# A third pair of buffers for expert weights, in the place of rows that are parked in DRAM

### What does this kernel compute?

```python
h = rmsnorm(x1, norm2_g)
# 32 experts in 4 groups: softmax picks the group, top 2 of its 8 experts
hid = silu(h @ w_gate[e]) * (h @ w_up[e])      # 1024 -> 256, for each routed token
y   = (hid * combine) @ w_down[e]              # 256 -> 1024
x2  = x1 + sum over the two experts of y
ple = rmsnorm(p @ w_ple, ple_norm_g)
x3  = x2 + ple * sigmoid(x2 @ w_ple_gate)
out = rmsnorm(x3, final_norm_g)
```

### Which lines change?

The first two column blocks of `z` for the four prompt tiles are stored in a DRAM tensor `x1_rows` once all rows are normalised. They become a third pair of buffers for gate and up (numbers 6 and 7); down keeps its two. SyncE loads gate and up two experts ahead instead of one. After the last expert's down matrix it reads x1 back, 2 MB, and then loads the four quarters of w_ple_gate. Since three and two buffers take turns, the loop's body has six experts instead of four; six experts stand before the loop and eight behind it, where it were four and four.

```diff
-NX = 4
-LOOPS = NE // NX
+NX = 6
+LAST = (NE // NX, NE % NX - 1)
...
+        def gate_slot(q):
+
+            return (0, 3, RING)[q % 3]
+
+        def slot(s, of=ring, spilled=z):
+
+            if s < RING:
+                return of[:, s, :].rearrange("p (a n) -> p a n", a=2)
+            return spilled[:, 2 * (s - RING):2 * (s - RING) + 2, 0:2, :].rearrange("p a b n -> p a (b n)")
...
-            def gate_up_in(i, par, gate_read="gu_done"):
-                e = 2 * i + par
-                for s, w3, used_up in ((3 * par, wg3, gate_read), (3 * par + 1, wu3, "gu_done")):
-                    sp.wait_ge(S[used_up], e - 1)
-                    load(s, ring[:, s, :], w3[bass.ds(e, 1), :, :].rearrange("e p n -> (e p) n"))
...
-            with sp.Fori(2, NE // 2) as i:
-                gate_up_in(i, 0)
-                down_in(i - 1, 1)
-                gate_up_in(i, 1)
-                down_in(i, 0)
-            down_in(NE // 2 - 1, 1)
+            def gate_up_part(i, q, m):
+
+                s = gate_slot(q) + m
+                load(s, slot(s), (wg3, wu3)[m][bass.ds(NX * i + q, 1), :, :].rearrange("e p (a n) -> (e p) a n", a=2))
+
+            def gate_up_in(i, q):
+                sp.wait_ge(S["gu_done"], NX * i + q - 2)
+                gate_up_part(i, q, 0)
+                gate_up_part(i, q, 1)
+
+            def down_in(i, q):
+                sp.wait_ge(S["d_done"], NX * i + q - 1)
+                load(down_slot(q), ring[:, down_slot(q), :], wd3[bass.ds(NX * i + q, 1), :, :].rearrange("e p n -> (e p) n"))
+
+            sp.wait_ge(S["h2_done"], TT)
+            for i in range(TT - 1):
+                sp.wait_ge(S["x1_sum"], WO.index((15, i)) + 1)
+                sp.dma_start(x1_d[i * P:(i + 1) * P, :], x1_rows(i)).then_inc(S["x1_out"], 16)
+            sp.wait_ge(S["x1_out"], 16 * (TT - 1))
+            sp.wait_ge(S["x1_sq"], TT)
+            gate_up_part(0, 2, 0)
+            gate_up_part(0, 2, 1)
...
+            for q in range(2, NX):
+                gate_up_in(*after(*after(0, q)))
+                down_in(0, q)
+            with sp.Fori(1, LAST[0]) as i:
+                for q in range(NX):
+                    gate_up_in(*after(*after(i, q)))
+                    down_in(i, q)
+            down_in(LAST[0], 0)
+            down_in(*LAST)
+            sp.wait_ge(S["gu_done"], NE - 2)
+            for i in range(TT - 1):
+                sp.dma_start(x1_rows(i), x1_d[i * P:(i + 1) * P, :]).then_inc(x_in[i], 16)
             for s, read, count in ((0, "gu_done", NE - 1), (1, "gu_done", NE - 1), (3, "gu_done", NE), (2, "d_done", NE - 1)):
                 sp.wait_ge(S[read], count)
                 load(s, slot2(s), gate_weights(s))
```

More of the change, by code:

```diff
@@ L134, in build @@
     h2_d = nc.dram_tensor("h2_rows", (T, D), F32, kind="Internal").ap()
+    x1_d = nc.dram_tensor("x1_rows", (SEQ, D), F32, kind="Internal").ap()
     moe_d = nc.dram_tensor("expert_rows", (2 * T, D), F32, kind="Internal").ap()
@@ L161, in build @@
         scratch = sb("scratch", [P, CT * T])
+        z_r = place("x1_parts", [P, TT, 4, 512])
         z = sb("z", [P, TT, 4, 512])
@@ L329, in pair @@
             return [bank[b], bank[b + 1]]
-        names = """const_in ident_in params_in states_in csum router_in gbc_in pbc_in dn_hi p_in cpar_T
+        names = """const_in ident_in params_in states_in csum router_in gbc_in x1_out dn_hi p_in cpar_T
             xT_ps ab_done stat_done z_done qk_T s_done o_done kvs_done oT_done tail_T
@@ L340, in build @@
             picks_done one_hot idx_done  v_parts k_parts xt_sb sil_done hid_done hT_ev  y_ready zero_x xs_act
-            xs_dve pool_codes ticks first_in x2_low0 out_act ov_load ov_gather ov_cur zs_sum st_sb sg_raw sg_sum
-            ov_hTsb ov_d ov_y ov_out ov_end x2_done x2T_ps x2T_low x2T_high pg_done sg_done x3_done x3_sq
+            xs_dve pool_codes ticks first_in x2_low0 out_act ov_load ov_cur zs_sum st_sb sg_raw sg_sum
+            ov_hTsb ov_d ov_y ov_end x2_done x2T_ps x2T_low x2T_high pg_done sg_done x3_done x3_sq
             x3_rstd out_done h2_out ple_raw high_read w_hi w_lo hlo_sb w_lo_own dn_lo ga_done""".split()
@@ L346, in build @@
         g_ps, g_sb = sem("g_ps"), sem("g_sb")
-        slot_in = [sem(f"slot_in{i}") for i in range(RING)]
+        slot_in = [sem(f"slot_in{i}") for i in range(RING + 2)]
         y_stored = [sem(f"y_stored{i}") for i in range(2)]
@@ L358, in plain @@
         def plain(i, q):
-            return isinstance(i, int) and (i, q) in ((0, 0), (LOOPS - 1, NX - 1))
+            return isinstance(i, int) and (i, q) in ((0, 0), LAST)
         def split_downs(i, q):
@@ L380, in after, with x1_rows @@
             return (i, q + 1) if q < NX - 1 else (i + 1, 0)
+        def x1_rows(i):
+            return z[0:rows(i), i, 0:2, :].rearrange("p a n -> p (a n)")
         def x_rows(i):
@@ L491, in gate_high, with parts, pair_parts, gate_landed @@
             return (cat_r[:, CHUNK:2 * CHUNK], cv_r[:, 0:CHUNK], ring_r[:, 4, :], ring_r[:, 5, :])[c]
-        LOADS = (4, 4, 4, 4, 0, 0)
+        LOADS = (4, 4, 4, 4, 0, 0, 0, 0)
+        GATHERS = -(-NT // len(X))
+        def gate_slot(q):
[4 more added lines that the diff above has]
+            return spilled[:, 2 * (s - RING):2 * (s - RING) + 2, 0:2, :].rearrange("p a b n -> p a (b n)")
+        def parts(s):
+            return slot(s, ring_r, z_r)
+        def pair_parts(s, k):
+            if s < RING:
+                return ring_r[:, s:s + 2, k * FF:(k + 1) * FF]
+            i, at = divmod(k, KT // 2)
+            return z_r[:, i:i + 3:2, at // 2, at % 2 * FF:(at % 2 + 1) * FF]
+        def gate_landed(i, q, m):
+            s = gate_slot(q) + m
+            return slot_in[s], 32 * i + 16 * (q // 3 + LOADS[s] + 1)
+        def down_slot(q):
+            return 2 + 3 * (q % 2)
+        def down_landed(i, q):
+            s = down_slot(q)
+            return slot_in[s], 48 * i + 16 * (q // 2 + LOADS[s] + 1)
         @block.sync
@@ L563, in _ @@
-            gate_up_in(1, 0, "ga_done")
-            gate_up_in(1, 1)
-            down_in(1, 0)
-            with sp.Fori(2, NE // 2) as i:
-                gate_up_in(i, 0)
-                down_in(i - 1, 1)
-                gate_up_in(i, 1)
-                down_in(i, 0)
-            down_in(NE // 2 - 1, 1)
+            def gate_up_part(i, q, m):
+                s = gate_slot(q) + m
+                load(s, slot(s), (wg3, wu3)[m][bass.ds(NX * i + q, 1), :, :].rearrange("e p (a n) -> (e p) a n", a=2))
@@ new lines, in _ @@
+            sp.wait_ge(S["x1_out"], 16 * (TT - 1))
+            sp.wait_ge(S["x1_sq"], TT)
+            gate_up_part(0, 2, 0)
+            gate_up_part(0, 2, 1)
+            sp.wait_ge(S["ga_done"], 1)
+            gate_up_part(0, 3, 0)
+            sp.wait_ge(S["gu_done"], 1)
+            gate_up_part(0, 3, 1)
+            for q in range(2, NX):
[5 more added lines that the diff above has]
+                    down_in(i, q)
@@ L580, in _ @@
                 sp.wait_ge(S["d_done"], NE + 1)
-                sp.wait_ge(slot_in[3], 16 * (LOADS[3] + NE // 2 + 1))
+                sp.wait_ge(slot_in[3], 16 * (LOADS[3] + NE // 3 + 2))
                 with sp.Fori(0, NOV) as j:
@@ L891, in router @@
                 if i == 0:
-                    pe.wait_ge(S["router_in"], 64)
+                    pe.wait_ge(S["router_in"], 80)
                 pe.wait_ge(S["h2T_sb"], 2 * (i + 1))
@@ L1001, in gate_up @@
             def gate_up(i, q, part):
-                i, par = 2 * i + q // 2, q % 2
-                e = 2 * i + par
+                e, par = NX * i + q, q % 2
                 high = cat_r[:, 0:2 * CHUNK].rearrange("p (m k n) -> p k m n", m=2, k=KT)
-                low = ring_r[:, 3 * par:3 * par + 2, :].rearrange("p m (k n) -> p k m n", k=KT)
                 out = bank[par][:, :]
@@ L1018, in gate_up @@
                 for k in range(KT):
-                    last = mm(out, XT_hi[par][:, k, :], low[:, k, :, :], False, k == KT - 1)
+                    last = mm(out, XT_hi[par][:, k, :], pair_parts(gate_slot(q), k), False, k == KT - 1)
                 last.then_inc(S["gu_done"], 1)
             def hid_T(i, q):
-                i, par = 2 * i + q // 2, q % 2
+                i, par = 3 * i + q // 2, q % 2
                 pe.wait_ge(S["hid_done"], 2 * i + par + 1)
@@ L1030, in down_plain @@
                 first = isinstance(i, int) and i == 0 and q == 0
-                i, par = 2 * i + q // 2, q % 2
-                pe.wait_ge(S["hT_ev"], 2 * (2 * i + par) + 1)
-                pe.wait_ge(slot_in[3 * par + 2], 16 * i + 16 * (LOADS[3 * par + 2] + 1))
+                e, par = NX * i + q, q % 2
+                pe.wait_ge(S["hT_ev"], 2 * e + 1)
+                pe.wait_ge(*down_landed(i, q))
                 if first:
@@ L1038, in down_plain @@
                 else:
-                    pe.wait_ge(S["y_ready"], 2 * (2 * i + par))
+                    pe.wait_ge(S["y_ready"], 2 * e)
                 for a in range(2):
```

(76 more changed lines are left out.)

### Where does the old version spend its time?

The page is one execution under the profiler, slowest core; times in us unless marked ns, Lnnn a source line. Parts: engine busy times, 40 slices in busy tenths (PEclk is TensorE's granted clock), DMA queues, the critical chain, the costliest instruction groups (busy, mean ns, idle before and its releaser), DMA issues.

```text
span 690.8 us, 11414 instructions
## 1 busy us (share of the span) xinstructions
PE 658.1 (95%) x3970; PEld 567.8 (82%) x3970; DVE 575.2 (83%) x808; ACT 408.5 (59%) x521; POOL 248.6 (36%) x182
## 2 busy tenths in 40 slices
PE   8999999998999999997999999999999999998996
PEld 5999999998998889846878888888878777766885
DVE  5599999987776474476899999999999999968785
ACT  7331322236262132375699999999999889862322
POOL 1151498979429230004233333333334343310001
PEclk9999999999999999997999999999999999999999
DMA  9651331121039272627489999999999999775211
GB/s 291 201 153 32 129 117 62 62 86 49 1 99 317 77 243 101 234 110 248 173 353 381 374 374 378 367 378 394 394 390 377 379 377 371 292 290 188 77 61 62
DMA packets 49532, 156.10 MB, mean 226 GB/s; under 512 B 6938, under 2 KB 28634, under 8 KB 36427
## 3 DMA queue, kind: packets, MB, share of 16 engines
q1 hardware_dynamic: 35905, 133.98, 51.6%
q10 hardware_dynamic: 9346, 12.13, 5.3%
q0 software_dynamic: 4240, 9.44, 3.8%
HBM read 143.55 MB, written 17.59 MB: 233 GB/s over the span
## 4 chain that ended last, share of the span: by engine, by line
PE 66%; DVE 11%; DMA 9%; issue 6%; ACT 4%; POOL 2%; ACTq 0%; SPq 0%; POOLq 0%; DVEq 0%
PE bank L606 62%; DMA ring<-in_w_expert_up 4%; PE bank L610 4%; DMA ring<-in_w_expert_down 2%; DMA out<-front 2%; ACT catT_parts L2037 1%; DVE front L1777 1%; DVE ring_parts L1445 1%; DVE front L1778 1%; DMA uext<-expert_rows 1%; DVE z L1412 1%; DVE front L1804 1%; POOL z L2403 1%; DMA scratch<-h_rows,sorted_tok 1%; POOL grs L2396 1%
## 5 line engine op out<-in xcount | busy, mean ns | idle before, releaser
L1445 DVE TENSOR_TENSOR ring_parts<-ring,catT_parts 128x2048 fp32r<-128x2048 f32 x64 | 143.6, 2281 | 0.0
L2037 ACT ACTIVATE catT_parts<-ring 128x2048 fp32r<-128x2048 f32 x64 | 122.6, 1916 | 9.1 <-PE bank L606 6.0
L606 PE MATMUL bank<-ring_parts,hT_high 128*128 128x256 f32 (+1 forms) x748 | 113.7, 296 | 0.0
L2449 POOL DMA_INDIRECT expert_rows<-scratch,cur_code x32 | 47.5, 1485 | 181.2 <-issue 126.2
L606 PEld LDWEIGHTS bank<-ring_parts,hT_high 128*128 128x128 f32 x748 | 100.6, 189 | 4.0 <-DVE ring_parts L1315 0.2
L1284 DVE SCALAR_TENSOR_TENSOR bank<-uext,cpar,bank 128x512 f32<-128x512 f32 x116 | 86.0, 741 | 0.0
L1634 DVE TENSOR_TENSOR ring_parts<-ring,down_high 128x2048 fp32r<-128x2048 f32 x30 | 68.8, 2294 | 7.7 <-ACT down_high L2142 6.2
L2296 POOL TENSOR_TENSOR ring_parts<-ring,ring_parts 128x2048 fp32r<-128x2048 f32 x11 | 51.7, 4702 | 58.6 <-ACT ring_parts L1852 58.6
L606 PE MATMUL bank<-ring_parts,catT_parts 128*128 128x256 f32 (+1 forms) x360 | 67.3, 324 | 2.5 <-DVE front_parts L1341 1.3
L606 PE MATMUL bank<-catT_parts,xT_odd 128*128 128x512 f32 x256 | 65.8, 400 | 1.5 <-ACT catT_parts L2037 1.5
L606 PEld LDWEIGHTS bank<-ring_parts,catT_parts 128*128 128x128 f32 x360 | 54.6, 191 | 8.9 <-issue 1.7
(11 more groups left out here) (342 smaller groups left out, 1281.4 us busy)
## 6 DMA issues: line engine op xcount, KB each, us to landing
ring<-in_w_expert_gate SPq DMA_DIRECT2D x32, 1024.0 KB, 5.5
ring<-in_w_expert_up SPq DMA_DIRECT2D x32, 1024.0 KB, 7.5
ring<-in_w_expert_down SPq DMA_DIRECT2D x32, 1024.0 KB, 8.1
ring<-in_w_in SPq DMA_DIRECT2D x12, 1024.0 KB, 7.0
ring<-in_w_out SPq DMA_DIRECT2D x4, 1024.0 KB, 5.0
ring<-in_w_ple_gate SPq DMA_DIRECT2D x4, 1024.0 KB, 7.5
catT<-in_x_prompt SPq DMA_DIRECT2D x4, 512.0 KB, 4.9
z<-in_x_prompt SPq DMA_DIRECT2D x4, 512.0 KB, 5.5
```

Source lines behind the costliest of these rows:

```text
L606: return nc.tensor.matmul(out, lhsT, rhs, start=start, stop=stop, skip_group_check=True)
L1445: V.tensor_tensor(ring_r[:, 3 * par + m, :], ring[:, 3 * par + m, :], cat_r[:, m * CHUNK:(m + 1) * CHUNK].bitcast(F32), ALU.subtract).then ...
L2037: A.activation(cat_r[:, m * CHUNK:(m + 1) * CHUNK], ring[:, s, :], ACT.Copy).then_inc(S["w_hi"], 1)
L2449: G.indirect_dma_start(moe_d, bass.IndirectOffsetOnAxis(ap=cur_code[0:r, par:par + 1], axis=0), yout[0:r, par, :], None, bounds_check=2 * ...
```

### What were the times without the change?

| what | value |
|---|---|
| time, median of 3 | 692.66 us (689.54 to 694.28) |
| profiled execution | 692.57 us, span 690.8 us |
| TensorE (PE) matmul busy | 658.1 us, 95% |
| VectorE (DVE) busy | 575.2 us, 83% |
| ScalarE (ACT) busy | 408.5 us, 59% |
| read from and written to HBM | 143.55 MB and 17.59 MB |
| from issue to landing, median of 32 loads of 1 MB | gate 5.5 us, up 7.5 us, down 8.1 us |
| shares of the chain that ended last | PE 66%, DVE 11%, DMA 9%, issue 6%, ACT 4% |

### Faster or slower?

New time over old: 1.0093, so slower.

The changed kernel takes 696.92 us (median of 14 runs), the kernel before 690.40 us (median of 14; the 692.66 us from which the forecast counts was the median of its first three): a ratio of 1.0093, with an interval of 1.0065 to 1.0121. It is slower, by 4.5 to 8.4 us. The profiled execution took 696.68 us, span 694.9 us.

What follows compares the result with a forecast made beforehand. TensorE was taken to pace the expert loop, with the DMA engines nearly full (0.96). The terms 692.7 - 1.6 + 1.0 gave about 692; a bit less loss in the last steps made it 691.5 us, range 687 to 696.

Steps and rivals of the forecast that it cites:

- 1.6 us gained in the loop: Expert loop: the third pair removes the waits for gate and up, giving back about 1.6 of 2.9 us.
- 1 us lost at the end: End of the kernel: reading x1 back delays the w_ple_gate quarters; most fits into slack, 1 us is lost.
- The sum itself: Whole kernel: 692.7 - 1.6 + 1.0, given as about 692.
- the last 0.6 us: Last steps: a bit less loss there, taking the forecast from about 692 to 691.5.
- the delay of the quarters, 5.5 us: End: 2.1 MB read back at 380 GB/s makes the quarters of w_ple_gate land about 5.5 us later.
- slack: End: ScalarE reads the last two quarters at 617.02 us without waiting, so most of the delay fits in.
- the way to the other side: Down's waits stay whole, late quarters hold up ScalarE's last copies: some 4 us, 697 us; slower by over 1%: 0.07.
- TensorE paces the loop: Expert loop, 380 to 500 us: TensorE is busy for all of 120 us, at granted clock 1.00.
- down would still be waited for: Expert loop: down keeps two buffers, its load behind two of gate and up, so its 2.1 us of waits remain.
- the store of 2 MB costs nothing: Before the first gathers: the 2 MB store falls where the DMA engines' load is light, at no cost.

### Why was the prediction wrong?

I forecast no change worth naming: 1.6 us gained in the loop by a third pair of buffers for gate and up, 1 us lost at the end by the read of x1 back from DRAM, 691.5 us with a range of 687 to 696. (The sum itself gives 692.1; the last 0.6 us came from no row.) The kernel took 696.92 us, 0.93% more than before.

**The main cause is the read of x1 in the queue ahead of the quarters of w_ple_gate.** The quarters are the last stage's weights, which ScalarE rounds before use. SyncE issued the read behind the last down load, and the quarters behind the read. With the read moved ahead of the last down load, and nothing else touched, the kernel took 691.81 us instead of 696.92. With a read of 1.5 MB put in that place of the kernel before, it took 695.55 us instead of 690.72 (that kernel's median over 35 runs). In every profile with a read there (the changed kernel, the kernel before with the read added, and the changed kernel with each down load issued ahead of gate and up) the time from the last down load to the first read of the experts' scattered rows is 22.5 to 23.0 us; in every one without (the kernel before, the changed kernel with the read moved, and the longer loop with two pairs of buffers) it is 18.4 us.

**The step that failed is the size of this term, 1 us instead of 4.4.** I took the delay of the quarters, 5.5 us, and let most of it vanish in slack, because ScalarE rounds the last two quarters only at 617 us and without waiting. The delay was right: the median from issue to landing of the four quarters went from 7.5 to 13.2 us. The slack was wrong twice. The first quarter decides: ScalarE's program rounds it at 610.43 us, ahead of the copies of the last expert's result, so when it comes late these copies and their scatter come late: 3.1 us of wait, 1.6 us of it on the path. And the last quarters had little slack either: in the kernel before the DMA engines ran empty between 615 and 617 us, just ahead of their rounding, and in the changed kernel ScalarE waits 4.1 us and comes to them at 622.77 us.

I had the late copies as the way to the other side, at about 697 us, and that is in the main what happened; I gave slower by over 1% only 0.07. That the measured 0.93% still lies within 1%, to which I gave 0.85, is luck, and so is the nearness to 697: that figure counted from 692.7 us, 2.3 us above the median of 14 runs, and took the waits for down as its other part.

**A second part of the term I did not see.** The last scatter took 5.4 us to land in the changed kernel and 2.6 before. The trace before held the price: its 32 scatters take 6.3 us in the median, among weight loads, and only for the last one were the loads over. Once the quarters came later, the last scatter was one among loads as well: 5.4, 5.8 and 5.1 us in the three profiles with the read in that place. There it landed 0.2 to 0.3 us behind the last quarter in SyncE's queue, which is the one that ScalarE rounds third: that wait ended at 622.77, 620.74 and 617.48 us, and the scatter let the next read go at 623.03, 620.96 and 617.74. Why a scatter among loads takes longer no run shows. The Trainium skill, in "DMA: Bandwidth & Descriptors", section "Queues, rings and completion order", says that each DMA engine serves the queues it has work for in turns, a packet at a time. The traces agree in so far as the loop's scatters land, in 6.3 us, while the DMA engines are busy with further loads 0.96 of the time; the rule does not give the price of it.

The 2.8 us between the two scatters are not the scatter's alone. In two of the three profiles with the read there, the chain that ended last went through the last quarter itself. With the read of 1.5 MB added to the kernel before, ScalarE rounded it at 620.74 us, VectorE took its remainder until 624.97 us, and only then came the first sum of the last stage; with down issued first the first sum came at 621.72 us in the same way. Both are late by the same read, and no run separates them.

**That TensorE paces the loop, and that down would still be waited for, was right.** TensorE's granted clock was 1.00 in the loop and it was idle for 2.9 us of 260 before (340 to 600 us) and 3.4 us after. The waits for gate and up went, 2.7 us in all; those for down stayed: 6.7 us in the changed kernel's profile and 2.8 with the read moved, whose loop is the same, against 2.1 before, so that they grew is not settled. Down keeps two buffers and stands behind two loads of 1 MB that are not needed until an expert later. With down issued ahead of them the waits went, and the kernel took 693.39 us, 3.5 us less, and TensorE's idle time from 500 to 590 us fell from 3.1 to 0.7 us.

**The gain of 1.6 us in the loop is not shown.** With the third pair and the order of loads as changed, TensorE was idle from 340 to 600 us for 3.4 us in one profile and 1.2 in the other; with two pairs, in three kernels, for 2.9, 4.4 and 2.7. The means differ by 1.0 us, the profiles of either kind by more. The kernel with the read moved, which keeps the third pair, is not faster than the kernel before (1.0010, 0.9979 to 1.0041).

**What stays open.** The stretch at the end holds 4.4 us, and the medians differ by 6.5 us, with an interval that begins at 4.5. Whether some of the rest lies in the longer code is not settled: the loop of six experts with two pairs of buffers and no store or read gave a ratio of 1.0018 (0.9982 to 1.0053). That the store of 2 MB costs nothing was not tried by itself; in the profiles the loop's first scatter is issued at 347.4 us in the changed kernel and at 348.7 in the kernel before, so no loss shows up to there. The read moved and down issued first were not tried together.

### What carries over to other kernels?

When a transfer is added to a queue, ask for each one behind it which instruction waits for it, and what stands behind that instruction in its engine's program; the first reader decides, not the average. Here the DMA engines were busy only 0.34 of the time for 10 us just before the crowded stretch, and the data's place was free: an issue order copied from the order of the program sent the read into the wrong 10 us. And when one stream gets more buffers than another, its loads should not be issued ahead of one that is needed sooner: that order cost 3.5 us here. Last, a short transfer's time is to be read among the traffic in which it will stand: 2.6 us for a scatter with the loads over, 5.1 to 5.8 us with them beside it.

### What did the runs show of the hardware?

The scatter of the last rows, issued by GpSimd, took 2.6 us to land where the loads on SyncE's queue were over (three profiles) and 5.1 to 5.8 us where loads stood there (three profiles), and then it landed 0.2 to 0.3 us behind the last of them; the median of the 32 scatters of the kernel before, most of them among loads, is 6.3 us. A stretch of 18.4 us without that crowding repeated to 0.02 us in three different kernels (18.38, 18.39, 18.37), while the idle time of TensorE in the loop, where it and the DMA engines are both nearly full, differed by 1.7 us between kernels with two pairs of buffers (2.7 to 4.4) and by 2.2 us between two whose loop is the same (1.2 and 3.4).
